# Moving one GpSimd power and two weight loads between the layers of a two-layer decoder trunk

## Chip, cores and metric

The kernel runs on the 8 cores of one Trainium2 chip. Each core does its own piece of the sequence and none waits for another. The metric is the device time in microseconds of the slowest core.

## What is computed

Two layers over `x` (2 x 8192 x 1024, f32). Each layer has a mixing part with three branches and a gated feed-forward part (FFN):

```python
h = rms_norm(x, norm1[l]);  z = h @ w_in[l]
x_pool, q, k, v, u_s, v_s, gates = jnp.split(z, splits, axis=-1)
y_a = pool_mixer(x_pool, w_pool[l], pool_scale[l]) @ w_proj_a[l]
q = apply_rope(rms_norm(q.reshape(B, S, N_Q_HEADS, HEAD_DIM), q_norm[l]), cos, sin)
k = apply_rope(rms_norm(k.reshape(B, S, N_KV_HEADS, HEAD_DIM), k_norm[l]), cos, sin)
y_b = swa_attention(q, k, v, sinks[l]) @ w_proj_b[l]
y_c = spatial_gating(u_s, v_s, w_s[l], b_s[l], sgu_v_norm[l]) @ w_proj_c[l]
merged = g[:, :, 0] * y_a + g[:, :, 1] * y_b + g[:, :, 2] * y_c     # g = sigmoid(gates)
x = x + merged @ w_out[l]
h = rms_norm(x, norm2[l]);  up = causal_dwconv(h @ w_up[l], conv_w[l], conv_b[l])
gate, val = jnp.split(up, 2, axis=-1);  x = x + (silu(gate) * val) @ w_down[l]
```

Attention looks back over a band of 128 positions in blocks of 128.

## The kernel before

Each core holds 2048 positions of its own and a halo of 384 ahead of them. A layer is 6 mixing tiles of up to 384 columns (`tau`), followed by 5 FFN tiles of up to 438 columns (`f`). An FFN tile has an up stage, 22 pairs of matmul groups (`up`, L585), and a down stage, 8 groups (`down`, L598). The attention works in blocks `o`; the first tile of layer 1 has the blocks 0 to 3.

The program is written out by hand for each engine, in a fixed order, with semaphores between the engines. Every engine and every DMA-issuing queue goes through its list strictly in that order: what stands behind a wait waits too.

- GpSimd (`gpsimd_program`) issues all weight loads, converting f32 to bf16, and does the powers x^-0.5: `power_qk(l, o)` (L1637) of the means of squares of a block's q and k, `power_v` (L1643) of the gating values.
- SyncE (`sync_program`) loads and stores activations: `x<-xf` stores the result of the FFN (L1848), `load_xn` (L1770) loads a coming tile.
- VectorE: for each block `weigh` (L1240, L1241), `sums_qk` (L1248, L1250: the input of the power), `rope_mul` (L1260, L1261), `rope_add` (L1268, L1269), `normed` (L1277: multiplies by the power), `mask` (L1286), `pv` (L1294 to L1300: divides the attention output, giving `attn_tm`), `down` (L1400: residual of the FFN).
- ScalarE: `tr` (L904: copies the transposed q and k), `exp` (L912), `at` (L919), `u` (L941) and `vgate` (L946, L951: gelu and squares), `pooled` (L927).
- TensorE: `kv` (L402), `q` (L413), `tr` (L439: transposes of `qkn`), `scores` (L450), `pv` (L464), `at` (L476: transposes of `attn_tm`), `pooled` (L492, L495), `u` (L526), `gate` (L540), `branch` (L556).

Between the layers (the seam) the down stage of layer 0's last FFN tile is interleaved with the first blocks of layer 1's first tile. VectorE's list there ends with `mask(1, 2, 0)`, `down` 7, `mask(1, 2, 1)`, `normed(1, 3)`, `pv(1, 2)`, `vgate_sums(1, 0)`, and so on. TensorE's goes `scores(1, 2, 1)`, `at(1, 1)`, `u(1, 0, 0)`, `pv(1, 2)`, `u(1, 0, 1)`, `tr(1, 3)`, `at(1, 2)`, `scores(1, 3, 0)`, `pooled(1, 0)`. ScalarE's goes `at(1, 1)`, `u(1, 0)`, `vgate(1, 0)`, `tr(1, 3)`, `at(1, 2)`, `exp(1, 3, 0)`, `pooled(1, 0)`. The transposes `tr` and `at`, the scores and `pv` share the PSUM banks 4 and 5; a group may write a bank when its last reader is done (`take`). `pooled(1, 0)` also waits for all three layer constants (`d_ab`: `poolA`, `poolA4`, `wsT`).

The constants may be loaded only when the stores of `xf` have landed, because they lie where `xf` and other FFN buffers lay (`poolA4_s` overlaps `xf`). Gate weight c (`Wgp[c]`, 1024 KB) lies over the up weights 6 + 2c and 7 + 2c, so its load waits for the up groups that read these. `xG`, the tile that SyncE loads at the end of the last up stage, lies over the space of gate weights 6 and 7.

Of the kernel before, what the change touches and what calls it, by code (L numbers as in the profile page):

```python
# [51 lines left out]
def tile_jobs(l, tau):  # L52
    if tau == 0:
        return [1, 2, 3]
    return [o for o in (3 * tau + 1, 3 * tau + 2, 3 * tau + 3) if o < NJOB[l]]
# [33 lines left out]
def n_mix(l, tau):  # L89
    return 11 * l + tau  # L90


def n_ffn(l, t):
    return 11 * l + 6 + t
# [1535 lines left out]
def gpsimd_program(nc, m):  # L1630
    p = nc.gpsimd

    def power_qk(l, o):
        J, h0 = J0[l] + o, (0 if o else 8)
        r = m.sm[:, J % 2, 10 + h0:20]
        p.wait_ge(m.v_rd, J + 1)
        p.tensor_tensor(out=r, in0=r, in1=m.cst[:, 0:1].broadcast_to([128, 10 - h0]), op=ALU.pow).then_inc(m.p_q, 1)  # L1637

    def power_v(l, tau):
        T, n = NMT * l + tau, len(tile_jobs(l, tau))  # L1640
        r = m.sm[:, 1, 28:28 + 4 * n]
        p.wait_ge(m.v_vw, 2 * T + 1)
        p.tensor_tensor(out=r, in0=r, in1=m.cst[:, 0:1].broadcast_to([128, 4 * n]), op=ALU.pow).then_inc(m.p_v, 1)  # L1643

    def layer_consts(l):
        p.dma_start(out=m.poolA[:], in_=m.poolA_d).then_inc(m.d_ab, 16)
        p.dma_start(out=m.poolA4[:], in_=m.poolA4_d).then_inc(m.d_ab, 16)
        p.dma_start(out=m.wsT[:], in_=m.wsT_d[l]).then_inc(m.d_ab, 16)

    def load_kv(l):  # L1650
        p.dma_start(out=m.Wkv[:].rearrange("p (q k) c -> p q k c", q=4), in_=m.wkv_d[l].rearrange("q p k c -> p q k c")).then_inc(m.d_kv, 16)

    def load_q(l):
        p.dma_start(out=m.Wq[:].rearrange("p (q k) c -> p q k c", q=4), in_=m.wq_d[l].rearrange("q p k c -> p q k c")).then_inc(m.d_q, 16)

    def load_x(l):
        p.dma_start(out=m.Wx[:].rearrange("p (q k) c -> p q k c", q=2), in_=m.wx_d[l].rearrange("q p k c -> p q k c")).then_inc(m.d_x, 16)

    def load_u(l):
        p.dma_start(out=m.Wu[:], in_=m.wu_d[l].rearrange("a p k c -> p a k c")).then_inc(m.d_u, 16)  # L1660

    def load_gp(l, c):
        p.dma_start(out=m.Wgp[c][:].rearrange("p (q k) c -> p q k c", q=4), in_=m.wgp_d[l, c].rearrange("q p k c -> p q k c")).then_inc(m.d_gp[c], 16)

    def load_out(l, c):
        p.dma_start(out=m.Wout[c][:], in_=m.wout_d[l, c]).then_inc(m.d_out[c], 16)

    def load_up(l, j):
        p.dma_start(out=m.Wup[j][:], in_=m.wup_d[l, j].rearrange("g p k c -> p g k c")).then_inc(m.d_up[j], 16)

    def load_dn(l, c):
        p.dma_start(out=m.Wdn[c][:].rearrange("p (q k) c -> p q k c", q=2), in_=m.wdn_d[l, c].rearrange("q p k c -> p q k c")).then_inc(m.d_dn[c], 16)

    load_kv(0)
    p.memset(m.ident[:], 0.0).then_inc(m.p_ini, 1)
    p.wait_ge(m.p_ini, 1)
    p.affine_select(out=m.ident[:], in_=m.ident[:], pattern=[[-1, 128]], compare_op=ALU.not_equal, fill=1.0, base=0,
                    channel_multiplier=1).then_inc(m.p_ini, 1)
    p.wait_ge(m.a_mn, 4)
    load_q(0)  # L1680
    load_x(0)
    p.dma_start(out=m.maskc[:], in_=m.maskc_d).then_inc(m.d_cp, 16)
    p.dma_start(out=m.maskp[:], in_=m.maskp_d).then_inc(m.d_cp, 16)
    p.dma_start(out=m.mask4[:], in_=m.mask4_d).then_inc(m.d_cp, 16)
    for l in range(2):
        p.dma_start(out=m.wpbd[:, l], in_=m.wpbd_d[l]).then_inc(m.d_cp, 16)
    load_u(0)
    p.wait_ge(m.v_hp, 8)
    p.wait_ge(m.v_h, 8)
    layer_consts(0)  # L1690
    for c in range(8):
        load_gp(0, c)
    for c in range(8):
        load_out(0, c)
    p.wait_ge(m.v_ini, 1)
    for l in range(2):
        for tau in range(NMT):
            if (l, tau) != (1, 0):
                for o in ([0] if tau == 0 else []) + tile_jobs(l, tau):
                    power_qk(l, o)  # L1700
                power_v(l, tau)
        T, F = NMT * l + NMT - 1, NFT * l + NFT - 1


        p.wait_ge(m.t_x, T + 1)
        p.wait_ge(m.t_u, 2 * T + 2)
        p.wait_ge(m.t_q, Q0[l] + NJOB[l] - 1)
        n = n_ffn(l, 0)
        for half in range(2):
            p.wait_ge(m.d_xn[n % 2][half], 16 * sum(1 for q in range(n + 1) if q % 11 and q % 2 == n % 2))  # L1710
        for j in range(6):
            load_up(l, j)
        for c in range(8):
            p.wait_ge(m.t_y, 24 * T + 3 * c + 3)
            load_up(l, 6 + 2 * c)
            load_up(l, 7 + 2 * c)
        p.wait_ge(m.v_h, 8 * (n_ffn(l, 0) + 1))
        p.wait_ge(m.v_fn, T + 1)
        p.wait_ge(m.a_at, Q0[l] + NJOB[l] - 1)
        for c in range(5):  # L1720
            load_dn(l, c)
        for c in range(5, 8):
            p.wait_ge(m.t_wo, 8 * T + 8)
            load_dn(l, c)
        if l == 0:
            u0 = 2 * NJ * F
            p.wait_ge(m.t_up, u0 + 2 * 2)
            load_kv(1)
            p.wait_ge(m.t_up, u0 + 2 * 4)
            load_q(1)  # L1730
            p.wait_ge(m.t_up, u0 + 2 * 5)
            load_x(1)
            p.wait_ge(m.t_up, u0 + 2 * 6)
            load_u(1)
            for c in range(4):
                p.wait_ge(m.t_up, u0 + 2 * (8 + 2 * c))
                load_gp(1, c)
            power_qk(1, 0)
            power_qk(1, 1)
            power_qk(1, 2)  # L1740
            p.wait_ge(m.t_dn, 8 * F + 8)
            for k in range(3):
                p.wait_ge(m.d_fs[k], 16 * ((8 * NFT - 1 - k) // 3 + 1))
            layer_consts(1)
            load_gp(1, 4)
            load_gp(1, 5)
            power_qk(1, 3)
            p.wait_ge(m.v_h, 8 * (n_mix(1, 1) + 1))
            load_gp(1, 6)
            load_gp(1, 7)  # L1750
            for c in range(4):
                load_out(1, c)
            power_v(1, 0)
            for c in range(4, 8):
                load_out(1, c)
# [99 lines left out]
def build_program():  # L1855
    nc = bass.Bass("TRN2", target_bir_lowering=False)
    with ExitStack() as st:
        m = Mem(nc, st)
        gpsimd_program(nc, m)
        sync_program(nc, m)  # L1860
        tensor_program(nc, m)
        scalar_program(nc, m)
        vector_program(nc, m)
    return nc
# [110 lines left out]
```

## Time and profile before

| | before |
|---|---|
| median of 3 runs | 1943.64 us (1943.21 to 2304.03) |
| profiled execution | 1943.89 us |
| its span on the slowest core | 1942.9 us (the eight: 1938.7 to 1942.9) |
| granted TensorE clock, mean | 0.984 of 2.4 GHz |
| PE (TensorE matmul) busy | 1850.4 us, 95% |
| DVE (VectorE) busy | 1366.7 us, 70% |
| ACT (ScalarE) busy | 920.5 us, 47% |
| POOL (GpSimd) busy | 174.7 us, 9% |

The times come from one profiled execution. A busy share is taken over the whole span; what a change at one place is worth is read from the waits at that place. The highest of the three runs, 2304.03 us, was disturbed by the chip's slower state and is not used.

### The profile page before, as it was taken

The page shows a single profiled execution, that of the slowest core. Times are in us where ns is not written, and L with a number is a line of the kernel's source. Part 1 is how long each engine was busy: PE and PEld are TensorE (multiplying, and loading weights), DVE is VectorE, ACT ScalarE, POOL GpSimd, SP SyncE. Part 2 cuts the span into 40 slices and gives each one's busy share as a digit, 9 for nine tenths or more (in the row PEclk, how much of TensorE's full clock was granted, in tenths as well). Part 3 has the DMA queues.
Part 4 walks back from the last instruction along what each step waited for, and adds up shares of the span by engine and source line. Part 5 has one row for each costly group of instructions (what it writes and reads, how often), then busy time and mean ns, then how long its engine had stood idle before and what let it go on. Part 6 is the DMA issues. An engine that isn't in the chain of part 4 may idle for free.

```text
span 1942.9 us, 37155 instructions; the slowest of 8 cores (1938.7 to 1942.9 us)
## 1 busy us (share of the span) xinstructions
PE 1850.4 (95%) x11763; PEld 1063.5 (55%) x11797; DVE 1366.7 (70%) x2556; ACT 920.5 (47%) x1569; POOL 174.7 (9%) x166
## 2 busy tenths in 40 slices
PE   3599999999999999999996899999999999999999
PEld 1366555555555555555553666555566555555555
DVE  3567767766695959595874677677658867777684
ACT  2445544544362626263643455445434545545362
POOL 4111011011200000000103110110022000000000
PEclk9799999999999999999998999999999999999999
DMA  9942122115994021211944621220199831212102
GB/s 187 180 79 68 55 66 78 37 51 129 185 191 117 35 65 48 57 56 56 173 104 78 118 68 52 68 75 27 59 190 181 164 83 31 75 40 66 48 23 57
DMA packets 106171, 170.99 MB, mean 88 GB/s; under 512 B 8960, under 2 KB 75776, under 8 KB 105984
## 3 DMA queue, kind: packets, MB, share of 16 engines
q0 software_dynamic: 31856, 63.41, 20.7%
q1 hardware_dynamic: 72832, 104.51, 17.8%
q8 instruction: 102, 1.67, 0.4%
q10 hardware_dynamic: 1296, 0.69, 0.2%
q14 instruction: 85, 0.70, 0.1%
HBM read 197.36 MB, written 34.64 MB: 119 GB/s over the span
## 4 chain that ended last, share of the span: by engine, by line
PE 93%; DVE 2%; issue 2%; ACT 1%; DMA 1%; POOL 0%; DVEq 0%; SPq 0%; ACTq 0%; POOLq 0%
PE ps L585 33%; PE ps L540 17%; PE ps L598 16%; PE ps L571 6%; PE ps L556 6%; PE ps L402 3%; PE ps L413 3%; PE ps L427 2%; PE ps L384 2%; PE ps L526 2%; PE ps L450 1%; DMA xA<-xw 1%; PE ps L464 1%; PE ps L476 0%; PE ps L439 0%
## 5 line engine op out<-in xcount | busy, mean ns | idle before, releaser
L585 PE MATMUL ps<-hF,Wup 128*128 128x438 bf16 (+3 forms) x3520 | 648.3, 342 | 0.0
L1382 DVE SCALAR_TENSOR_TENSOR acc<-ps,vecs_s,acc 128x436 f32<-128x436 f32 (+3 forms) x880 | 530.4, 650 | 45.5 <-ACT acc L973 43.4
L973 ACT ACTIVATE acc<-ps,vecs_s 128x436 f32<-128x436 f32 (+3 forms) x440 | 308.3, 702 | 448.4 <-PE ps L585 442.3
L585 PEld LDWEIGHTS ps<-hF,Wup 128*128 128x128 bf16 x3520 | 341.8, 97 | 292.8
L540 PE MATMUL ps<-hM,Wgp 128*128 128x384 bf16 (+3 forms) x2304 | 394.1, 315 | 3.6 <-ACT th L963 3.6
L598 PE MATMUL ps<-gT,Wdn 128*128 128x436 bf16 (+3 forms) x1760 | 317.9, 341 | 0.0
L540 PEld LDWEIGHTS ps<-hM,Wgp 128*128 128x128 bf16 x2304 | 223.7, 98 | 127.2 <-issue 7.9
L598 PEld LDWEIGHTS ps<-gT,Wdn 128*128 128x128 bf16 x1760 | 170.3, 97 | 144.0 <-issue 0.2
L1350 DVE SCALAR_TENSOR_TENSOR th<-th,ps 128x384 f32<-128x384 f32 (+3 forms) x288 | 149.1, 518 | 119.3 <-PE ps L556 111.2
L963 ACT ACTIVATE th<-ps 128x384 f32<-128x384 f32 (+3 forms) x288 | 132.7, 462 | 147.5 <-PE ps L540 109.9
L1400 DVE TENSOR_TENSOR xf<-ps,xf 128x436 f32<-128x436 f32 (+3 forms) x80 | 47.6, 597 | 164.8 <-PE ps L598 164.8
L1392 DVE TENSOR_TENSOR gT<-acc 128x436 bf16<-128x436 f32 (+3 forms) x220 | 129.4, 588 | 7.3 <-ACT acc L980 6.3
L571 PE MATMUL ps<-merged,Wout 128*128 128x384 bf16 (+3 forms) x768 | 120.7, 313 | 4.3 <-DVE merged L1363 2.7
L980 ACT ACTIVATE acc<-acc 128x436 f32<-128x436 f32 (+3 forms) x220 | 120.0, 545 | 9.8 <-DVE acc L1382 9.8
L1637 POOL TENSOR_TENSOR sm<-sm,cst 128x10 f32<-128x10 f32 (+1 forms) x37 | 71.6, 1940 | 562.5 <-DVE sm L1250 562.5
L571 PEld LDWEIGHTS ps<-merged,Wout 128*128 128x128 bf16 x768 | 73.4, 98 | 44.6 <-issue 7.1
L912 ACT ACTIVATE ex<-ps 128x1024 bf16<-128x1024 f32 (+2 forms) x70 | 68.3, 975 | 52.1 <-PE ps L450 52.0
L402 PE MATMUL ps<-Wkv,hM 128*128 128x512 bf16 (+1 forms) x263 | 70.2, 408 | 11.6 <-DVE hM L1220 6.4
L556 PE MATMUL ps<-attnT,Wgp 128*128 128x384 bf16 (+3 forms) x384 | 73.1, 313 | 0.0
L413 PE MATMUL ps<-Wq,hM 128*128 128x512 bf16 x279 | 68.8, 391 | 0.1
L1240 DVE TENSOR_TENSOR qkg<-ps,rows_s 128x512 f32<-128x512 f32 x35 | 24.1, 688 | 61.5 <-ACT sqr L888 61.2
L1371 DVE SCALAR_TENSOR_TENSOR xr<-ps,xr 128x384 f32<-128x384 f32 (+2 forms) x88 | 46.6, 530 | 25.9 <-PE ps L571 25.7
(138 smaller groups left out, 1574.3 us busy)
## 6 DMA issues: line engine op xcount, KB each, us to landing
Wup<-wup POOLq DMA_DIRECT2D x44, 512.0 KB, 24.4
Wgp<-wgp POOLq DMA_DIRECT2D x16, 1024.0 KB, 25.5
x<-xr SPq DMA_DIRECT2D x72, 192.0 KB, 1.9
Wdn<-wdn POOLq DMA_DIRECT2D x16, 704.0 KB, 60.4
xr<-xw SPq DMA_DIRECT2D x40, 192.0 KB, 4.4
xf<-x SPq DMA_DIRECT2D x32, 218.0 KB, 3.3
x<-xf SPq DMA_DIRECT2D x32, 218.0 KB, 2.8
xf<-x SPq DMA_DIRECT2D x32, 205.0 KB, 3.7
```

The lines of the kernel that those rows point to most:

```text
L402: i = t.matmul(ps[:, 3, 0:w], lhsT=h[:, kc, h0:h0 + 128], rhs=m.Wkv[:, kc, 0:w], start=(kc == 0), stop=(kc == 7))
L413: i = t.matmul(ps[:, 2, :], lhsT=h[:, kc, h0:h0 + 128], rhs=m.Wq[:, kc, :], start=(kc == 0), stop=(kc == 7))
L540: i = t.matmul(ps[:, b, 0:w], lhsT=m.Wgp[c][:, n * 8 + kc, :], rhs=m.hM[tau % 2][:, kc, 0:w], start=(kc == 0), stop=(kc == 7))
L556: i = t.matmul(ps[:, b, 0:w], lhsT=m.Wgp[c][:, w0 + kk, :], rhs=buf[:, kk, 0:w], start=(kk == 0), stop=(kk == nk - 1))
L571: i = t.matmul(ps[:, b, 0:w], lhsT=m.Wout[c][:, kc, :], rhs=m.merged[:, kc, 0:w], start=(kc == 0), stop=(kc == 7))
L585: i = t.matmul(ps[:, b, 0:w], lhsT=m.Wup[j][:, gv, kc, :], rhs=m.hF[:, kc, 0:w], start=(kc == 0), stop=(kc == 7))
L598: i = t.matmul(ps[:, b, 0:w], lhsT=m.Wdn[c][:, j, :], rhs=m.gT[:, j, 0:w], start=(j == 0), stop=(j == NJ - 1))
L963: a.activation(out=m.th[G % 5][:, 0:w], in_=ps[:, p % 2, 0:w], func=AF.Tanh, scale=0.5).then_inc(m.a_g, 1)
L973: a.activation(out=m.acc[:, v % 3, gv, 0:w], in_=ps[:, (2 * v + gv) % 5, 2:2 + w], func=AF.Identity, scale=m.vecs[:, l, 62 + ch * 3 + 2:62 ...
L1350: v.scalar_tensor_tensor(out=th, in0=th, scalar=1.0, in1=ps[:, 6 + p % 2, 0:w], op0=ALU.add, op1=ALU.mult).then_inc(m.v_g, 1)
L1382: v.scalar_tensor_tensor(out=acc, in0=ps[:, (2 * q + gv) % 5, k:k + w], scalar=m.vecs[:, l, 62 + ch * 3 + k:62 + ch * 3 + k + 1], in1=acc, ...
L1392: v.tensor_tensor(out=m.gT[:, j, 0:w], in0=m.acc[:, q % 3, 0, 0:w], in1=m.acc[:, q % 3, 1, 0:w], op=ALU.mult).then_inc(m.v_mu, 1)
```

## The change

It touches GpSimd's list between the layers. The loads of gate weights 4 and 5 are issued in the last up stage of layer 0, each after the up groups that read the space under it, right behind gate weights 0 to 3. The third block's power, `power_qk(1, 3)`, stands right behind that of the block before, ahead of the wait for the last `down` (`t_dn`), the waits for the stores (`d_fs`) and the constants.

```diff
             load_x(1)
             p.wait_ge(m.t_up, u0 + 2 * 6)
             load_u(1)
-            for c in range(4):
+            for c in range(6):
                 p.wait_ge(m.t_up, u0 + 2 * (8 + 2 * c))
                 load_gp(1, c)
             power_qk(1, 0)
             power_qk(1, 1)
             power_qk(1, 2)
+            power_qk(1, 3)
             p.wait_ge(m.t_dn, 8 * F + 8)
             for k in range(3):
                 p.wait_ge(m.d_fs[k], 16 * ((8 * NFT - 1 - k) // 3 + 1))
             layer_consts(1)
-            load_gp(1, 4)
-            load_gp(1, 5)
-            power_qk(1, 3)
             p.wait_ge(m.v_h, 8 * (n_mix(1, 1) + 1))
             load_gp(1, 6)
             load_gp(1, 7)
```

## Rows read from the trace of the kernel before

**Rows 1.** Page, part 4: shares of the chain that ended last, by engine

```profile
PE 93%; DVE 2%; issue 2%; ACT 1%; DMA 1%; POOL 0%; DVEq 0%; SPq 0%; ACTq 0%; POOLq 0%
```

**Rows 2.** Timeline of TensorE: start us, duration us, line, operation, count, idle before

```profile
1047.17 0.65 PE L464 MATMUL ps<-Vaug,ex 128*128 128x65 bf16 x16
1047.65 1.04 PE L526 MATMUL ps<-hM,Wu 128*128 128x258 bf16 x8
1056.30 0.69 PE L439 MATMUL ps<-ident,qkn 128*128 128x128 bf16 x5 [7.61 <-DVE attn_tm L1300]
...
1063.40 0.43 PE L492 MATMUL ps<-poolA_s,xab 128*64 128x2 bf16 x6 [3.06 <-ACT ex L912]
...
1074.50 3.19 PE L402 MATMUL ps<-Wkv,hM 128*128 128x512 bf16 x7 [0.22 <-issue]
...
1087.28 1.68 PE L402 MATMUL ps<-Wkv,hM 128*128 128x512 bf16 x7
```

**Rows 3.** Timeline of VectorE, the seam

```profile
1032.21 0.83 DVE L1260 TENSOR_TENSOR ro<-qkg,cosT 128x640 f32<-128x640 f32 x1
...
1041.95 0.17 DVE L1250 TENSOR_SCALAR sm<-sm 128x10 f32<-128x10 f32 x1
1042.13 0.83 DVE L1260 TENSOR_TENSOR ro<-qkg,cosT 128x640 f32<-128x640 f32 x1
...
1045.73 0.68 DVE L1286 TENSOR_TENSOR ex<-ex,maskc_s 128x1024 bf16<-128x1024 bf16 x1
1053.98 0.82 DVE L1277 TENSOR_TENSOR qkn<-ro,sm 128x640 bf16<-128x640 f32 x1 [7.57 <-POOL sm L1637]
1054.72 0.16 DVE L1294 TENSOR_TENSOR sm<-ps,rows_s 128x8 f32<-128x8 f32 x1
```

**Rows 4.** Timeline of GpSimd, last up stage and seam

```profile
966.24 0.74 POOL L1663 DMA_DIRECT2D Wgp<-wgp  x1 [5.04 <-PE ps L585]
...
1032.24 2.60 POOL L1637 TENSOR_TENSOR sm<-sm,cst 128x10 f32<-128x10 f32 x1 [15.15 <-DVE sm L1250]
1048.59 0.59 POOL L1646 DMA_DIRECT2D poolA_s<-poolA  x1 [13.75 <-DMA x<-xf]
...
1051.73 2.00 POOL L1637 TENSOR_TENSOR sm<-sm,cst 128x10 f32<-128x10 f32 x1
...
1082.94 1.98 POOL L1637 TENSOR_TENSOR sm<-sm,cst 128x10 f32<-128x10 f32 x1 [21.02 <-DVE sm L1250]
```

**Rows 5.** Timeline of ScalarE, the seam

```profile
1010.11 1.76 ACT L836 ACTIVATE msq<-xG 128x384 bf16<-128x384 f32 x4
...
1048.78 1.28 ACT L941 ACT_TABLE_LOAD   x1 [2.42 <-PE ps L526]
...
1051.49 0.84 ACT L951 ACTIVATE sqv<-vraw 128x768 f32<-128x768 f32 x1
1057.14 0.70 ACT L904 ACTIVATE qk<-ps 128x640 bf16<-128x640 bf16 x1 [4.81 <-PE ps L439]
```

**Rows 6.** DMA issues, 880 to 1120 us: count, KB each, median us to landing

```profile
Wgp<-wgp POOLq DMA_DIRECT2D x8, 1024.0 KB, 15.3
...
xG<-x SPq DMA_DIRECT2D x1, 576.0 KB, 4.0
xna<-x SPq DMA_DIRECT2D x1, 576.0 KB, 14.5
...
wsT_s<-wsT POOLq DMA_DIRECT2D x1, 128.0 KB, 6.9
```

**Rows 7.** Waits, 1078 to 1200 us: total us, times, longest us

```profile
PE ps L427 <- DVE qkg L1241: 0.9, 1, 0.9
```

**Rows 8.** Timeline of GpSimd on core 1

```profile
1028.54 2.60 POOL L1637 TENSOR_TENSOR sm<-sm,cst 128x10 f32<-128x10 f32 x1 [15.15 <-DVE sm L1250]
...
1078.70 1.98 POOL L1637 TENSOR_TENSOR sm<-sm,cst 128x10 f32<-128x10 f32 x1 [20.59 <-DVE sm L1250]
```

**Rows 9.** One two-microsecond stretch, TensorE: stretch, length, busy, clock, DMA, GB/s

```profile
1050.00:1052.00 2.00, 0.00 (x0) 0.86 0.27 28
```

## The prediction

> **What bounds the kernel now.** I read the page first: matrix work makes up 93% of the chain that ended last [rows 1], so TensorE sets the end and only time in which TensorE stands still can be won. The waits of TensorE by line between the layers came next: its longest is 7.6 us, before the transposes of L439, put down to `attn_tm`. I then followed that wait through the four timelines, starting at TensorE and going back.
>
> The reader should see this in them. TensorE ends the second half of `u(1, 0)` at 1047.65 + 1.04 = 1048.7 and starts `tr(1, 3)` at 1056.30 [rows 2]. The transposes write PSUM bank 4, which holds what `pv(1, 2)` left; VectorE's `pv(1, 2)` must have read it. VectorE starts that at 1054.72, right behind `normed(1, 3)` at 1053.98, before which it stood for 7.57 us, for GpSimd's power [rows 3]. GpSimd ran this power at 1051.73 for 2.00 us [rows 4]. Its input was there at 1041.95 + 0.17 = 1042.1 [rows 3]. In between GpSimd waited 13.75 us for the last stores of `xf`, until 1048.59, and then issued three constants and two gate weights, 3.1 us of issuing (1048.59 to 1051.73) [rows 4]. So 9.6 us passed between a ready input and the power, and VectorE, in order, carried the delay on to TensorE although `pv(1, 2)` doesn't use that power.
>
> **The change part by part.**
>
> Power first. With nothing ahead of it, the power starts as the second block's did: its input ended 0.1 us before 1032.24. That gives 1042.2. I take the longer duration, 2.60, since VectorE is busy beside both of these, against 2.00 while VectorE stood still [rows 4]. It ends at 1044.8. VectorE reaches `normed(1, 3)` only after the mask that ends at 1045.73 + 0.68 = 1046.4 [rows 3], so 1.6 us of cover is left and GpSimd is off the path. `normed(1, 3)` runs about 1046.4 to 1047.2, 7.6 us earlier.
>
> This 7.6 us doesn't pass through whole. First `pv(1, 2)` on VectorE needs TensorE's `pv(1, 2)`, which starts at 1047.17 and ends at 1047.8 [rows 2]; it starts at about 1048.0 instead of 1054.72. From its start to the transposes is 56.30 - 54.72 = 1.58 us as before, so `tr(1, 3)` starts at 1049.6, 6.7 us earlier. Then ScalarE must copy the transposed block out. It has in front of this a table load at 1048.78, the two gelus and the squares, which start at 1051.49 and take 0.84: it is busy until 1052.3 and is not moved by the change, since it hangs on TensorE's `u(1, 0)` [rows 5]. The transposes are done by about 1050.3 (0.69 at the low clock), so ScalarE is now the later one by 2 us. The copy starts at 1052.3 instead of 1057.14: **4.8 us earlier**, the value I take.
>
> What hangs behind that copy is a strict chain: transposes of attention, their copy, `scores(1, 3, 0)`, its exponential, `pooled(1, 0)` at 1063.40, waiting for that exponential [rows 2]. It moves by 4.8 us as a block, to 1058.6.
>
> Next wait of `pooled(1, 0)`: all three constants. Their issue doesn't move, as it still waits for the stores: 1048.59, and the last of the three is issued 1.1 us later [rows 4]. The last took 6.9 us to land [rows 6], so 1056.6. That leaves 2.0 us of cover (6.8 before). One transfer comes closer to it. SyncE's load of `xna`, first half, waits for `normed(1, 3)` and for the same stores; before, the first of the two ended last, at 1053.98 + 0.82 = 1054.8 [rows 3]; now it will go at about 1048.3, beside the constants. The same 576 KB took 4.0 us as `xG` on quiet engines [rows 6]. A lower bound of its price is nothing: it is issued 0.3 us ahead of the constants and can be nearly through when their data starts. The nearer row above is all of its 4.0 us put ahead of the constants: 4.0 - 2.0 = 2.0 us lost. I take 0, since 4.0 is from issue to landing, and the constants have a like stretch of their own in their 6.9.
>
> Gate weights 4 and 5. Four of their kind go out in the last up stage, the fourth at 966.24 after 5.04 us of waiting for TensorE [rows 4]. Two more follow by the same step of some 5.8 us, at 972 and 978, 0.76 us each, while GpSimd has nothing else until `power_qk(1, 0)`. Each lands within 15.3 us (median of the eight [rows 6]): 993 for the last. SyncE's `xG` is issued at the end of the up stage, near 991; its half of 576 KB took 4.0 us [rows 6], the other of 960 KB some 6.7 by size (my estimate). ScalarE reads it at 1010.11 [rows 5], so ten further us are covered; without the cover each us late would cost one. TensorE doesn't wait for weights in the mixing tile either: its only wait over 0.2 us from 1078 to 1200 is for VectorE [rows 7]. So neither the earlier nor the less crowded weights give anything there. Where they stood, 1.5 us of issuing goes away; gate weights 6 and 7, four output weights and the value power move up, none of them waited for. Value: 0. `power_v` then comes behind its input at 1053.8, far ahead of its reader, which moves to 1064.3.
>
> Sum: -4.8 + 0 + 0 = -4.8 us. The profiled execution took 1943.89 us (span 1942.9 plus 1.0 around it), 0.25 above the median 1943.64. Subtracted from the median: **1938.8 us**. All cores have the same stretch: from the second block's power to the next one after the seam it is 50.70 us on core 0 and 50.2 on core 1 [rows 4, 8], so all move alike and the slowest stays so.
>
> **The clock.** In this stretch the granted clock falls to 1.2 GHz near 1051, after TensorE had stood since 1048.7 (the two microseconds from 1050 show 0.86 on average [rows 9]); the first matmuls of the next `kv` then take 3.19 us for the seven, against 1.68 in the one at 1087.28 [rows 2]. After the change TensorE still mostly stands from 1048.7 to 1058, so I expect the same level there, and the burst 4.8 us earlier. If the full clock were there for this burst, 1.5 us more would be won; if it came later than before, as much could be lost. The 0.5 us between the stretches of two cores [rows 4, 8] is what the clock and all else make between cores now, so I take 0.
>
> **A rule against the change.** VectorE's two products after the sums run beside the second block's power at 0.83 us, and at 0.83 at 1042.13 with GpSimd idle [rows 3]: VectorE loses nothing, only the power grows by 0.6. The Trainium skill (SBUF — State Buffer, on the shared port pair) says that an operation of VectorE with two SBUF inputs and a GpSimd one that reads SBUF exclude each other for a whole instruction, whichever starts first. By the rule the moved power could stall VectorE, for the result of rival 1 instead of the sum above; the trace disagrees with a stall on VectorE's side.
>
> **Rivals.**
> 1. VectorE is stalled by the moved power for its 2.0 us. The mask then ends at 1048.4, TensorE's `pv(1, 2)` starts at 1048.6 instead of 1047.17, and the second half of `u(1, 0)` and with it ScalarE 1.4 us late: gain 3.4, 1940.2 us. Against it: the equal 0.83 above. Chance 0.06.
> 2. Constants late behind `xna`: gain between 2.8 and 4.8, 1940.8 us at the far end. For it: only 2.0 us of cover. Against it: above. 0.14.
> 3. The other side: the constants are held as `xna` itself was in the crowd, where it took 14.5 us against 4.0 [rows 6]. 10.5 us more put them at 1067.1, 8.5 late: 1943.6 - 4.8 + 8.5 = 1947.3 us. It decides from 2.0 + 4.8 = 6.8 us of delay on. Against it: the crowd was 4 MB of gate weights ahead in the queues; now they come behind the constants. 0.03.
> 4. The whole 7.6 us is won, 1936.0 us: only if ScalarE's gelus weren't in the way. Against it: its rows. Or the clock helps by 1.5, 1937.3. Together 0.09.
> 5. The change does nothing (another wait ends at the same time, 1943.6). Every other input of the transposes was there by 1048.7. 0.03.
>
> **How the numbers follow.** Forecast 0.65 (4.3 to 5.4 won: 1938.2 to 1939.3). The range adds rivals 1, 2 and the clock's part of 4: **1936.9 to 1941.0**, leaving out about 1.5 in 10. No case reaches 2% (38.9 us, about what a measurement of this kernel tells from no change): faster 0.01, within 0.98, slower 0.01.
>
> **What would show it.** In the changed profile: the power of `power_qk(1, 3)` at about 1042 and 2.6 us; VectorE's 7.57 us gone; the copy of `tr(1, 3)` directly behind the squares of ScalarE at 1052.3; TensorE's wait before L439 short (0.9) and a new one of some 3 us before the transposes of L476, for ScalarE's copy; `pooled` released by ScalarE, not by a DMA; two gate weights issued at about 972 and 978. Wrong: a DMA as releaser of `pooled`, VectorE's products above 0.83, or a `kv` at the end of the seam with another duration than 3.19.

## The result, and the profile after

The changed kernel takes 1939.82 us in the median, the kernel before in the same comparison 1944.23 us. The ratio is 0.9977 with a 95% interval of 0.9969 to 0.9986, a gain of 4.5 us (2.7 to 6.0). That is within 2%. The forecast was 4.8 us won, 1938.8 us, with 4.3 to 5.4 for its case; the gain lies in it, though its interval reaches beyond on both sides. The profiled execution took 1938.99 us with a span of 1937.9 us. Core 6 is the slowest of it, where it was core 0 before.

Timeline of GpSimd on core 6 after the change, last up stage and seam (start us, duration us, line, operation, idle before):

```profile
971.69 0.74 POOL L1663 DMA_DIRECT2D Wgp<-wgp  x1 [5.50 <-PE ps L585]
978.12 0.74 POOL L1663 DMA_DIRECT2D Wgp<-wgp  x1 [5.69 <-PE ps L585]
...
1031.46 2.59 POOL L1637 TENSOR_TENSOR sm<-sm,cst 128x10 f32<-128x10 f32 x1 [15.15 <-DVE sm L1250]
1041.52 2.49 POOL L1637 TENSOR_TENSOR sm<-sm,cst 128x10 f32<-128x10 f32 x1 [7.47 <-DVE sm L1250]
1047.99 0.59 POOL L1646 DMA_DIRECT2D poolA_s<-poolA  x1 [3.98 <-DMA x<-xf]
...
1078.25 1.98 POOL L1637 TENSOR_TENSOR sm<-sm,cst 128x10 f32<-128x10 f32 x1 [19.76 <-DVE sm L1250]
```

The two gate weights go out near 972 and 978, and the third block's power runs 10.1 us behind the second block's; it was 19.5 us before [rows 4]. From the first power shown to the last, which I call the seam, it is 46.79 us here and 50.70 us on the slowest core before. The other parts of these two spans hardly differ: up to the first power 1031.46 against 1032.24, behind the last 1937.9 - 1078.25 = 859.7 against 1942.9 - 1082.94 = 860.0. So 3.9 of the 5.0 us between the two spans were won in the seam, 0.8 is where the cores stood at its start, and 0.3 lies behind it.

VectorE on the same core:

```profile
1042.12 0.82 DVE L1261 TENSOR_TENSOR sqr<-qkg,sinT 128x640 f32<-128x640 f32 x1
...
1045.59 0.82 DVE L1277 TENSOR_TENSOR qkn<-ro,sm 128x640 bf16<-128x640 f32 x1
1047.33 0.17 DVE L1294 TENSOR_TENSOR sm<-ps,rows_s 128x8 f32<-128x8 f32 x1 [0.93 <-PE ps L464]
```

ScalarE:

```profile
1049.02 1.28 ACT L941 ACT_TABLE_LOAD   x1 [3.42 <-PE ps L526]
...
1051.74 0.84 ACT L951 ACTIVATE sqv<-vraw 128x768 f32<-128x768 f32 x1
1052.49 0.69 ACT L904 ACTIVATE qk<-ps 128x640 bf16<-128x640 bf16 x1
```

TensorE (the last line, behind the second dots, is from core 0):

```profile
1047.03 1.91 PE L526 MATMUL ps<-hM,Wu 128*128 128x258 bf16 x8
1048.92 0.69 PE L439 MATMUL ps<-ident,qkn 128*128 128x128 bf16 x5
1053.42 0.58 PE L476 MATMUL ps<-ident,attn_tm 128*128 128x128 bf16 x4 [3.82 <-ACT qk L904]
...
1058.69 0.43 PE L492 MATMUL ps<-poolA_s,xab 128*64 128x2 bf16 x6 [3.02 <-DMA wsT_s<-wsT]
...
1057.32 0.42 PE L492 MATMUL ps<-poolA_s,xab 128*64 128x2 bf16 x6 [3.19 <-DMA wsT_s<-wsT]
```

VectorE's wait of 7.57 us is gone and its products take 0.82 us beside the power. The copy of the transposes follows ScalarE's squares without a gap, and TensorE waits 3.82 us for it in the new place. Two things are new. The second group of `u(1, 0)` took 1.91 us instead of 1.04, so ScalarE's table load comes later. And `pooled` is put down to the last constant, `wsT`, on cores 0 and 6; core 6 waits as long for it as the others do for ScalarE, core 0 some 0.15 us longer.

The granted clock, in stretches of two microseconds on core 6 (stretch, length, busy, clock, DMA share, GB/s), shows the first: it fell between 1046 and 1048, some four microseconds earlier than on core 0 before [rows 9].

```profile
1046.00:1048.00 2.00, 2.00 (x28) 0.74 0.28 105
1048.00:1050.00 2.00, 1.61 (x10) 0.50 0.13 5
```

Read on all eight cores, the two executions give this table. "Table load" is the start of ScalarE's load for the gelus, "copy" its start on the third block's transposes, "pooled" TensorE's start on L492, all counted from the second block's power; "rest" is the span behind the seam:

| | table load | copy | pooled | seam | rest |
|---|---|---|---|---|---|
| before, 8 cores | 16.5 to 17.9 | 24.7 to 24.9 | 31.0 to 31.2 | 50.2 to 50.7 | 859.8 to 860.1 |
| after, 6 cores, `u` 1.04 us | 16.5 to 16.6 | 20.0 | 26.2 to 26.4 | 44.4 to 44.7 | 859.8 to 860.0 on three, 861.6 to 862.0 on cores 0, 1, 7 |
| after, cores 3 and 6, `u` 1.91 us | 17.9, 17.6 | 21.4, 21.0 | 27.6, 27.2 | 46.8, 46.8 | 860.1, 859.7 |

Before, three cores had a `u` group of 1.91 us as well, and it cost nothing, because the copy waited for the power anyway. After, it costs all it takes. `pooled` moved by 4.8 us on the six cores with the short group. Behind it they won 0.8 to 1.2 us more, and cores 3 and 6 next to nothing: from `pooled` to the end of the seam it is 19.1 to 19.5 us before, 18.2 to 18.4 on the six after, 19.2 and 19.6 on the two. The granted clock goes with it. This is the whole stretch from `pooled` to the end of the seam, on core 2 before, core 2 after and core 6 after:

```profile
1061.60:1081.08 19.48, 15.08 (x107) 0.70 1.06 179
1056.52:1074.80 18.28, 13.09 (x107) 0.83 1.08 166
1058.69:1078.25 19.56, 15.12 (x106) 0.69 1.07 166
```

What the forecast took as 0 is thus +0.8 to +1.2 us in the seam of six cores and -1.0 to -1.4 on two.

There is a third place, far behind the seam. In the last mixing tile of layer 1, behind a wait of 2.31 us for ScalarE, the clock falls on cores 0, 1 and 7 and on none of the others, and on no core of the execution before. Core 0, then core 2, with the same work:

```profile
1452.00:1454.00 2.00, 2.00 (x15) 0.67 1.09 183
1454.00:1456.00 2.00, 2.00 (x11) 0.50 1.11 166
...
1452.00:1454.00 2.00, 2.00 (x21) 1.00 0.98 136
1454.00:1456.00 2.00, 2.00 (x21) 1.00 1.05 164
```

That costs these cores 1.7 to 2.0 us, behind the seam, of the 5.6 to 6.0 that they won in it. So core 0, with a seam of 44.7 us, ends at 1937.7 us, and core 6, with one of 46.8 us, at 1937.9 us. The mean span of the eight cores fell by 4.6 us: 5.4 won in the seam, 0.6 lost behind it, 0.1 ahead of it.

### The profile page after: what moved, and what is told of

The parts are those of the page before. It is cut to its first block, busy times and chain, and to the rows that moved or that the text cites. A ratio compares the mean times of both kernels' runs of the same rounds, so it can differ in the third digit from the quotient of the medians.

```text
span 1937.9 us, 37157 instructions; the slowest of 8 cores (1933.7 to 1937.9 us)
## 1 busy us (share of the span) xinstructions
PE 1849.5 (95%) x11763; PEld 1063.1 (55%) x11797; DVE 1367.0 (71%) x2556; ACT 921.1 (48%) x1569; POOL 174.7 (9%) x166
## 3 DMA queue, kind: packets, MB, share of 16 engines
q0 software_dynamic: 31856, 63.41, 20.7%
q1 hardware_dynamic: 72832, 104.51, 18.3%
## 4 chain that ended last, share of the span: by engine, by line
PE 93%; DVE 2%; issue 2%; DMA 2%; ACT 1%; POOL 0%; SPq 0%; DVEq 0%; ACTq 0%; POOLq 0%
PE ps L585 33%; PE ps L540 17%; PE ps L598 16%; PE ps L571 6%; PE ps L556 6%; PE ps L402 3%; PE ps L413 3%; PE ps L427 2%; PE ps L384 2%; PE ps L526 2%; PE ps L450 1%; DMA xA<-xw 1%; PE ps L464 1%; DMA wsT_s<-wsT 0%; PE ps L476 0%
## 5 line engine op out<-in xcount | busy, mean ns | idle before, releaser
L571 PEld LDWEIGHTS ps<-merged,Wout 128*128 128x128 bf16 x768 | 73.4, 98 | 44.6 <-issue 7.1
L1371 DVE SCALAR_TENSOR_TENSOR xr<-ps,xr 128x384 f32<-128x384 f32 (+2 forms) x88 | 46.6, 531 | 25.8 <-PE ps L571 25.7
## 6 DMA issues: line engine op xcount, KB each, us to landing
Wgp<-wgp POOLq DMA_DIRECT2D x16, 1024.0 KB, 19.4
```

Source lines behind the costliest of these rows:

```text
L571: i = t.matmul(ps[:, b, 0:w], lhsT=m.Wout[c][:, kc, :], rhs=m.merged[:, kc, 0:w], start=(kc == 0), stop=(kc == 7))
```

## The experiments

All are written on the changed kernel, except `before_fill`. Each is compared with the kernel before on the same chip (medians 1943.80, 1943.57 and 1943.48 us in the three comparisons).

**The power alone, and the weights alone.**

```diff
# power_only
-            for c in range(6):
+            for c in range(4):
...
             layer_consts(1)
+            load_gp(1, 4)
+            load_gp(1, 5)
# weights_only
-            power_qk(1, 3)
             p.wait_ge(m.t_dn, 8 * F + 8)
...
             layer_consts(1)
+            power_qk(1, 3)
```

> Only the power of the third block is moved ahead of the waits; gate weights 4 and 5 stay behind the constants. I compare the seam, from the start of the second block's power to the start of the next tile's first power on GpSimd: 50.2 to 50.7 us on all cores before, 44.4 to 44.7 on six cores and 46.8 on two after the whole change. Theory (the power was what TensorE waited for, ScalarE's gelus take over, the rest is TensorE's clock): the same two lengths as the whole change, 44.5 where the second u(1,0) group runs at the full clock (1.04 us) and 46.8 where it runs at the low one (1.91 us); about 1939.5 us. Rival (the two gate weights out of the way make the rest of the seam faster, 1.2 us beyond the 4.8 expected): some 45.7 us on the fast cores, 1940.7 us.

> Only gate weights 4 and 5 are moved to the up stage; the power stays behind the waits for the stores and the constants. Theory: the power starts 1.5 us earlier (two issues of 0.76 us fewer in front of it), VectorE still waits for it, some 6 us, and the transposes of L439 and everything behind move by 1.5 us, ScalarE's squares being done by then: seam 48.7 to 49.2 us on all cores, about 1942.7 us. Rival (the weights' place is worth nothing by itself): 50.2 to 50.7 us. Rival (less crowding speeds up the rest): under 48 us.

Measured: `power_only` 1939.28 us, ratio 0.9976 (0.9966 to 0.9987), the ratio of the whole change. Its seams are 44.5 to 44.9 us, on all eight cores with a `u` of 1.04 us; the second length, 46.8, didn't occur. So what the seam won beyond the forecast isn't the weights' either. Nor is it the slow `u` group that holds the time down: without one on any core, the profiled execution took 1939.62 us, no less than that of the whole change. Four cores, with core 2, the slowest, among them, take 861.6 to 861.7 us behind the seam, the others 859.8 to 859.9: there the clock falls in the last mixing tile again. The constants show a small price: on core 2 `wsT` took 9.0 us and `pooled` started at 26.8 instead of 26.2.

`weights_only`: 1942.24 us, ratio 0.9992 (0.9983 to 1.0002), not told apart from no change by its time, but by its seams of 47.8 to 48.0 us it won 2.5 us. GpSimd on core 4:

```profile
1046.41 0.59 POOL L1646 DMA_DIRECT2D poolA_s<-poolA  x1 [13.64 <-DMA x<-xf]
...
1048.06 2.00 POOL L1637 TENSOR_TENSOR sm<-sm,cst 128x10 f32<-128x10 f32 x1
```

The power starts 1.65 us behind the first constant, 3.14 before [rows 4], and `pooled` came at 29.5 to 29.8, 1.5 us earlier, as expected. Another 1.0 us was won behind `pooled`, which I hadn't expected; the clock in that stretch is 0.83 on core 2, as after the whole change. On three cores some 1.8 us were lost again in the last mixing tile. The two parts don't add up (2.5 and 6 alone, 6 together): once the power stands ahead, there are no issues in front of it to take away.

**The constants.** `xna_late` keeps the neighbour away from them; `consts_behind` puts them into the crowd.

```diff
# xna_late, SyncE's list, (l, tau) == (1, 0)
                         y.wait_ge(m.d_fs[k], 16 * ((8 * NFT - 1 - k) // 3 + 1))
+                    y.wait_ge(m.d_ab, 48 * 2)
# consts_behind
-            layer_consts(1)
             p.wait_ge(m.v_h, 8 * (n_mix(1, 1) + 1))
             load_gp(1, 6)
             load_gp(1, 7)
+            layer_consts(1)
```

> The whole change, and SyncE's first load of xna also waits until the three constants have landed, so that they have the DMA engines to themselves at first. Theory: the constants took up to 9.0 us (wsT) instead of 6.9 only because the 576 KB of xna went beside them; alone they land within 6.9 us again on every core, and pooled(1, 0) is released by ScalarE's exponential on all cores. Seam as after the change, since only 0.15 us was lost on one core: 44.4 to 44.7 us, 46.8 where the clock is low. Rival (the constants are slower for another reason, as the earlier gate weights): wsT stays at 8 to 9 us on some cores.

> The whole change, but gate weights 6 and 7 are issued ahead of the three constants instead of behind them: the place of rival 3, constants held in the crowd. Theory (the cover of pooled(1, 0) is used up, each us that the constants come late costs one): two gate weights are 2 x 1024 KB, 11 to 12 us of transfer by the 5.9 us steps of the up stage, and 1.5 us of issuing, so the constants land near 1057 + 13 = 1070 where pooled could start at 58.6: some 11 us lost, seam 55 to 57 us, about 1950 us, slower than before the change. Rival (queues share the engines so that small transfers pass): wsT lands within 10 us of its issue, seam under 48 us.

Measured: `xna_late` 1939.47 us, ratio 0.9975 (0.9964 to 0.9986). `pooled` is released by ScalarE on all eight cores; seams 44.3 to 44.6 us, and 46.8 and 46.9 on the two cores whose `u` took 1.91 us. DMA issues of the changed kernel on core 6 (count, KB each, median us to landing):

```profile
xna<-x SPq DMA_DIRECT2D x1, 576.0 KB, 5.6
poolA_s<-poolA POOLq DMA_DIRECT2D x2, 256.0 KB, 7.5
wsT_s<-wsT POOLq DMA_DIRECT2D x1, 128.0 KB, 9.0
```

The same in `xna_late`, core 6:

```profile
xna<-x SPq DMA_DIRECT2D x1, 576.0 KB, 12.4
poolA_s<-poolA POOLq DMA_DIRECT2D x2, 256.0 KB, 5.9
wsT_s<-wsT POOLq DMA_DIRECT2D x1, 128.0 KB, 7.1
```

`xna` beside them does make the constants late: `wsT` took 6.1 to 9.0 us on the eight cores of the changed kernel and 4.9 to 7.5 us in `xna_late`, 1.5 us less in the mean (4.9 to 7.2 before the change). Against [rows 6] it was late by up to 2.1 us: just the cover of 2.0 us. That it would land within 6.9 us on every core was a miss; three took 7.0 to 7.5.

`consts_behind`: 1951.21 us, ratio 1.0041 (1.0026 to 1.0056), slower than before the change. TensorE on core 6:

```profile
1053.04 0.61 PE L450 MATMUL ps<-qk 64*128 64x512 bf16 x2 [1.05 <-ACT attnT L919]
1070.28 0.42 PE L492 MATMUL ps<-poolA_s,xab 128*64 128x2 bf16 x6 [16.63 <-DMA wsT_s<-wsT]
```

`pooled` at 37.4 to 39.8 us and seams of 56.8 to 58.1 us, just above the 55 to 57 expected on seven cores. In the mean of the eight cores `pooled` starts 12.5 us later than in the changed kernel and the seam is 12.6 us longer. The last constant landed 18.4 to 20.7 us after its issue: the small transfers did not pass the 2 MB issued ahead of them in their queue.

**TensorE's clock.** `fill` gives TensorE matmuls in its waits whose results nobody reads; `before_fill` does it with the kernel before the change (30 ahead of `tr(1, 3)` and 4 behind it), and `fill_xna` adds the wait of `xna_late`. The edit of `fill`:

```diff
+    def fill(n):
+        take(1)
+        for k in range(n):
+            t.matmul(ps[:, 1, :], lhsT=m.ident[:], rhs=m.Wkv[:, k % 8, :], start=True, stop=True)
...
             scores(1, 2, 1)
+            fill(6)
             at(1, 1)
...
             tr(1, 3)
+            fill(13)
             at(1, 2)
+            fill(4)
             scores(1, 3, 0)
+            fill(12)
             pooled(1, 0)
...
             pv(1, 3)
+            fill(7)
             sgu(1, 0)
+            fill(4)
             at(1, 3)
```

> The whole change, and TensorE fills its waits in the seam with matmuls whose results nobody reads: 6 ahead of at(1,1), 13 behind tr(1,3), 4 ahead of scores(1,3,0), 12 ahead of pooled(1,0), 7 ahead of sgu(1,0), 4 ahead of at(1,3), each 512 columns into PSUM bank 1, sized to fit inside the waits at the full clock. Theory (what differed between the 4.8 us that I forecast and the lengths measured is TensorE's clock): the granted clock stays at 1.00 through the seam on all cores; the second u(1,0) group takes 1.04 us everywhere, so no core has the 46.8 us; pooled stays at about 26.2 us behind the second block's power; gate and the kv burst run at the full clock (kv 1.9 us instead of 3.3): seam about 41 to 42 us on all eight cores, some 3 us under the fast cores of the change, 1934 to 1936 us. Rival (the clock is no cause, the differences are DMA contention): seams stay at 44.5 and 46.8 us, the kv burst at 3.3 us.

> The kernel before the change, with the same filling matmuls as the run fill (30 in the long wait ahead of tr(1,3), and 4 instead of 13 behind it), so that TensorE's clock stays up. Theory (at one clock the change is worth exactly the 4.8 us that ScalarE's list leaves of the 7.6): ScalarE's copy of the third block still 24.8 us behind the second block's power, pooled near 30.6, seam 4.8 us over that of fill, 46.1 to 46.5 us on all cores, 4.2 us under the 50.5 of the kernel before; about 1939.5 us. Rival (the extra microsecond of the change has another cause than the clock): the difference to fill is 6 us, seam 47.3 us.

> The run fill, and SyncE's first load of xna waits for the constants. In fill, pooled(1, 0) was released by wsT on four of the eight cores, up to 0.9 us late, on the slowest core of that run too. Theory (xna beside the constants is what makes them late, and the slowest core pays it): wsT lands within 7 us of its issue, pooled at 25.8 us on every core, seam 41.3 us on every core; 1936.2 us, 0.5 under fill. Rival (they are late without xna too): some cores stay at 41.6 to 42.4 us.

| | copy | pooled | seam | `kv` burst (8) | time, ratio |
|---|---|---|---|---|---|
| `before_fill` | 24.5 to 24.7 | 30.3 to 30.6 | 45.8 to 46.1 | 1.89 us | 1940.24, 0.9978 (0.9965 to 0.9991) |
| `fill` | 20.0 to 20.1 | 25.8 to 26.7 | 41.3 to 42.4 | 1.89 us | 1936.71, 0.9964 (0.9950 to 0.9977) |
| `fill_xna` | 20.0 to 20.1 | 25.8 to 25.9 | 41.3, one 41.5 | 1.89 us | 1935.63, 0.9955 (0.9940 to 0.9970) |

Timeline of TensorE on core 5 in `fill`:

```profile
1049.44 2.97 PE L606 MATMUL ps<-Wkv,ident 128*128 128x512 bf16 x13
...
1067.56 1.89 PE L402 MATMUL ps<-Wkv,hM 128*128 128x512 bf16 x8
```

Two stretches of the same core (stretch, length, busy, clock, DMA share, GB/s):

```profile
1052.00:1054.00 2.00, 1.57 (x10) 1.00 1.14 245
...
1066.00:1068.00 2.00, 1.85 (x19) 1.00 1.12 172
```

The clock stays at its upper level of 2.4 GHz, no core has a long `u` group, and the `kv` burst takes 1.89 us where most cores of the kernel before needed 3.62 for the same eight matmuls. At one clock the cores differ only where the constants came late, and the change is worth 45.8 - 41.3 = 4.5 us: 24.5 - 20.0 at the copy, passed through unchanged to the end. The 4.8 of the forecast holds 0.3 us of low clock in the transposes that the copy waited for before. The filling matmuls themselves win 3.2 us on a core of the changed kernel with a short `u` group and 5.5 on one with a long group, and 4.6 before the change, all in the seam.

The whole time shows less of it: 1936.71 us missed the 1934 to 1936 expected of `fill`, and 1940.24 us is above the 1939.5 expected of `before_fill`. Behind the seam all eight cores now take longer, 861.4 to 861.6 us in `fill`, 861.3 to 862.1 in `before_fill`, and seven of eight in `fill_xna` (861.2 to 862.2), where the kernel before took 859.8 to 860.1. The clock that stays up in the seam falls in the last mixing tile instead. The difference between `before_fill` and `fill` is nearly free of that, since all cores of both pay it; the times differ by 3.5 us and not by 4.5 because the constants come 0.9 us late on the slowest core of `fill`, as the next lines tell.

In `fill` the constants released `pooled` on four cores, 0.3 to 0.9 us late, core 5, the slowest, among them. `fill_xna` takes that away on every core, as expected. Its time is 1.1 us lower than that of `fill`, in another comparison; the intervals overlap.

**ScalarE's list, and an attempt on the constants.**

```diff
# gelu_between
             u(1, 0)
-            vgate(1, 0)
             tr(1, 3)
+            vgate_gelu(1, 0)
             at(1, 2)
+            vgate_squares(1, 0)
             exp(1, 3, 0)
# consts_split; split_gelu has both
             p.wait_ge(m.t_dn, 8 * F + 8)
+            p.dma_start(out=m.poolA[:], in_=m.poolA_d).then_inc(m.d_ab, 16)
+            p.dma_start(out=m.wsT[:], in_=m.wsT_d[1]).then_inc(m.d_ab, 16)
             for k in range(3):
                 p.wait_ge(m.d_fs[k], 16 * ((8 * NFT - 1 - k) // 3 + 1))
-            layer_consts(1)
+            p.dma_start(out=m.poolA4[:], in_=m.poolA4_d).then_inc(m.d_ab, 16)
```

> The whole change, and ScalarE takes the copy of the transposes of the third block between its gelus: u, tr(1,3), gelu of the gates, at(1,2), their squares, exp(1,3,0), instead of u, gelu, squares, tr, at, exp. Theory (ScalarE's list is the bound after the change, the 4.8 of 7.6 us): the copy starts at about 18.4 us behind the second block's power instead of 20.0, the exponential 1.7 us earlier, and pooled could start at 24.5 instead of 26.2; the constants land between 23.6 and 26.5, so pooled is now released by a DMA on most cores and 0.5 to 1.7 us are won: seam 43 to 44 us on fast cores. Rival (ScalarE isn't the bound): seam unchanged at 44.5 us, TensorE waiting for VectorE.

> The whole change, but of the three constants only poolA4, which lies over xf, waits for the stores; poolA and wsT go out right behind the last down group. Theory (pooled(1, 0) has just enough cover): nothing is won on most cores, pooled released by ScalarE on all cores, poolA4 as the only transfer beside xna landing 5 to 7 us after its issue: seam 44.4 to 44.7 us and 46.8 where the clock is low. Rival (the constants cost more than 0.2 us on most cores): seam under 44.3 us.

> Both: ScalarE's copy between the gelus, and two of the three constants issued ahead of the wait for the stores. Theory: pooled at about 24.5 us on all fast cores, released by ScalarE: 1.7 us won in full, seam about 42.8 us with the same clock, 1937.5 us. Rival (something else stands behind ScalarE): under 1 us won against the change.

`gelu_between`: 1938.66 us, ratio 0.9975 (0.9965 to 0.9984), seams 43.9 to 44.8 us; of the five cores with a short `u`, three are above the 43 to 44 expected. ScalarE on core 5:

```profile
1049.04 0.60 ACT L941 ACTIVATE uT<-ps 128x516 f32<-128x516 f32 x1
1049.54 0.70 ACT L904 ACTIVATE qk<-ps 128x640 bf16<-128x640 bf16 x1
```

TensorE on core 5, on core 1, and core 1's stretch from `pooled` to the end of the seam:

```profile
1057.94 0.43 PE L492 MATMUL ps<-poolA_s,xab 128*64 128x2 bf16 x6 [5.21 <-DMA wsT_s<-wsT]
...
1053.21 0.43 PE L492 MATMUL ps<-poolA_s,xab 128*64 128x2 bf16 x6 [3.06 <-ACT ex L912]
...
1053.21:1072.53 19.32, 14.76 (x107) 0.70 1.07 163
```

The copy starts at 18.3 us instead of 20.0, as it should if ScalarE's list was the bound, and `pooled` at 24.6 on the one core with a short `u` where ScalarE released it. On five cores the constants now hold it, up to 26.7, and take the gain back. The clock takes some as well: on core 1, where nothing else stood in the way, `pooled` came 1.7 us earlier but the seam, 43.9 us, is only 0.6 us shorter, since the stretch behind ran at 0.70 instead of 0.83.

`consts_split`: 1939.36 us, ratio 0.9988 (0.9971 to 1.0005); `split_gelu`: 1939.38 us, ratio 0.9979 (0.9969 to 0.9989). Both missed their expectations. In `consts_split` a constant, not ScalarE, released `pooled` on three cores, up to 0.6 us late, and core 3 has a seam of 46.5 us though its `u` took 1.04 us: the clock behind `pooled` was 0.68 there. In `split_gelu` the seams are 43.9 to 46.7 us instead of 42.8, and 43.9 even on core 5, where ScalarE released `pooled` at 24.6, so the clock takes part of the gain there as in `gelu_between`. GpSimd on core 1 of `split_gelu`:

```profile
1043.54 0.59 POOL L1744 DMA_DIRECT2D poolA_s<-poolA  x1
1044.13 0.54 POOL L1745 DMA_DIRECT2D wsT_s<-wsT  x1
1050.42 0.53 POOL L1748 DMA_DIRECT2D poolA_s<-poolA  x1 [5.75 <-DMA x<-xf]
```

SyncE's queue on core 1, the last store:

```profile
1044.71 0.32 SPq L1849 DMA_DIRECT2D x<-xf  x1
```

`poolA4` goes out at 19.4 us, the first constant of the changed kernel at 16.5 (1047.99 - 1031.46): the last store now landed about 3 us later, behind two constants issued just ahead of it. The early constants delay the stores on which the third waits. `consts_split`, which differs from the changed kernel in nothing else, shows it on every core: the third constant goes out at 18.6 to 19.6 us, the first of the changed kernel at 16.2 to 16.5.

**What won, together:** the change, `xna` behind the constants, ScalarE's copies between its gelus, and the filling matmuls (6 instead of 13 behind `tr(1, 3)`).

> Everything that won something: the change, the filling matmuls (6 instead of 13 behind tr(1,3)), xna behind the constants, and ScalarE's copies between its gelus. Theory (ScalarE's list is the bound once power and clock are out of the way, then the constants): ScalarE's path would let pooled start at 24.1 us, the constants, issued 16.4 to 17.4 us behind the second block's power and landing 5 to 7 us later, allow 22.3 to 24.9; seam 39.6 to 40.5 us, 1935 us. Rival (the constants or VectorE bind already): 41.3 us as in fill_xna.

`all_xna`: 1932.59 us, ratio 0.9935 (0.9912 to 0.9959), 12.6 us won, 8 to 17 by the interval. The two medians give 10.9, which fits the seams better (50.45 - 39.92 = 10.5 in the mean of the cores); the runs of the kernel before hold one of 1956.68 us in this comparison. The forecast of 1935 us missed by 2.4. Seams 39.6 to 40.4 us on all cores, inside the expectation, and 859.6 to 860.3 us behind them: in this execution no core lost in the last mixing tile. On four cores the constants release `pooled` again, on core 7 with 1.08 us of wait: they are the next bound. TensorE on core 7:

```profile
1052.61 2.76 PE L606 MATMUL ps<-Wkv,ident 128*128 128x512 bf16 x12
1056.46 0.31 PE L492 MATMUL ps<-poolA_s,xab 128*64 128x2 bf16 x6 [1.08 <-DMA wsT_s<-wsT]
```

## Why the prediction came out as it did

- **The place of the gain, and ScalarE as the next bound: right.** The power at 2.49 us beside a busy VectorE (2.60 taken), `tr(1, 3)` off VectorE's wait, copy at 20.0 instead of 24.8, `pooled` 4.8 us earlier on six cores. `gelu_between` shows ScalarE's list as the bound by moving it, and `before_fill` against `fill` the size without the clock, 4.5 us.
- **The weights at 0: right beside the moved power** (`power_only` has the ratio of the change). Alone they are worth 1.5 us of issuing in front of the power, and 1.0 more behind `pooled`, where the clock was higher.
- **The constants at 0, bounds 0 and 2.0: right, with nothing to spare.** They took up to 9.0 us against the 6.9 reckoned with, 2.1 more, and cost 0.15 us at most in the changed kernel, 0.5 in `power_only`. A DMA as releaser of `pooled`, one of the forecast's signs of being wrong, did appear on two cores. Rival 2's mechanism is real (`xna_late`), its price small while ScalarE is late. Rival 3's price is real too, but only with the crowd in front (`consts_behind`).
- **The clock at 0: wrong in size.** This is the step "so I expect the same level there, and the burst 4.8 us earlier ... so I take 0". I read the 0.5 us between two cores as what the clock can make. So "all move alike" was wrong too. The 0.5 us was small because the wait for the power swallowed a slow `u` group, a cover that the change takes away: 1.0 to 1.4 us lost on two cores. On the other six the clock gave 0.8 to 1.2 us behind `pooled`, and the `kv` burst, whose length was another of the signs, took 3.12 to 3.36 us for eight matmuls on five of them where most cores needed 3.62 before. And on three of these six it took 1.7 to 2.0 us back in the last mixing tile, a place that the forecast didn't look at. `power_only` shows that this last part is enough to hold the time down without any slow `u` group. So the seam won 3.6 to 6.0 us by core, and the total came close to 4.8 by luck: three terms of the clock, all taken as 0, nearly cancelled.
- **Rival 1 (VectorE stalled by the moved power) fell:** 0.82 and 0.83 us for its products beside the power, as without it [rows 3]. The Trainium skill's rule that an operation with two SBUF inputs and GpSimd's exclude each other for a whole instruction (SBUF — State Buffer, on who interferes with whom) shows here on GpSimd's side at most: 2.5 to 2.6 us for the power in company, 2.0 alone.

What stays open: why TensorE's clock falls some microseconds earlier, in the `u` groups or in the last mixing tile, on some cores and not on others, with the same work in the same order. The number of cores with a slow `u` group was 0 to 3 of 8 in the single execution profiled of each unfilled kernel, with the gate weights early and late, and with `xna` beside the constants and behind them; these runs name no cause.

## What to carry to other kernels

When an in-order engine waits for something that the next instruction doesn't need, price its removal at the next engine in line, not at the wait: here 7.6 us of wait gave 4.5 to 4.8, because ScalarE was busy until then. A long wait also covers other lateness, here a matmul group at half clock and constants landing up to 2 us later; list what it covers before calling those free. In a stretch that is waits more than work, reading every core, and filling TensorE's waits once as a test, separates the clock's part from the rest. Then read the time behind the stretch as well, core by core: part of what a stretch wins can be lost at a later wait.

## What the runs showed that I had not expected

- Matmuls that compute nothing, placed in TensorE's waits, win 4.6 us of the seam in the kernel before (50.5 to 45.8 us), about as much as the change. In the whole time `before_fill` has 1940.24 us against 1943.48, 3.2 us: the rest is lost in the last mixing tile of layer 1, where the clock falls on all eight cores instead of on none.
- An activation load of 576 KB issued half a microsecond ahead of 640 KB of converted constants makes these land 1.5 us later in the mean of the cores, and two constants issued a microsecond ahead of a 217 KB store make the store land some 3 us later. The loads and stores of activations and the constants are issued from different queues, SyncE's and GpSimd's; where they meet the runs don't show.
- In the changed kernel the seam has two lengths on different cores of one execution, 44.5 and 46.8 us; with the clock held up it has one, to within 0.3 us (`fill_xna`).
